# Two sets of raw expert-weight buffers, and expert 0's split moved into the last projection block

**Profiler page.** One profiled execution on the slowest core, in us unless ns is written; L12 is line 12 of the kernel. 1 busy time (PEld: TensorE's weight loads), 2 busy tenths in 40 slices (PEclk: granted clock), 3 DMA queues, 4 the chain that ended last, 5 costly groups with the idle time before them and its releaser, 6 DMA issues.

```text
span 1673.0 us, 20227 instructions
## 1 busy us (share of the span) xinstructions
PE 1499.4 (90%) x7374; PEld 1182.7 (71%) x7374; DVE 1003.0 (60%) x1183; ACT 680.5 (41%) x662; POOL 421.2 (25%) x560
## 2 busy tenths in 40 slices
PE   3999799689889999999999996799998999899993
PEld 3788789688889999999998885554454554454541
DVE  3678965996977834433334434766665665665624
ACT  4322133113223223322233225576666666666641
POOL 1297999900694000000000001111111111111100
PEclk9999899989999999999999998799999999999997
DMA  6323233243233434544444444699999999999955
GB/s 179 76 76 102 76 107 100 71 125 104 76 111 117 124 122 121 205 123 126 125 126 151 145 170 161 238 391 384 384 373 374 370 382 370 364 379 381 371 202 231
DMA packets 167231, 343.50 MB, mean 205 GB/s; under 512 B 25442, under 2 KB 112674, under 8 KB 155256
## 3 DMA queue, kind: packets, MB, share of 16 engines
q1 hardware_dynamic: 154672, 321.80, 55.0%
q0 software_dynamic: 5632, 15.96, 2.6%
q10 hardware_dynamic: 6872, 4.99, 1.0%
HBM read 336.89 MB, written 20.50 MB: 214 GB/s over the span
## 4 chain that ended last, share of the span: by engine, by line
PE 44%; DMA 25%; DVE 23%; ACT 5%; issue 2%; ACTq 0%; POOL 0%; DVEq 0%; SPq 0%; POOLq 0%
PE PS L978 30%; DMA mraw_b<-w_up 23%; PE PS L1093 7%; DVE mLg L1720 4%; DVE spL L1289 4%; ACT mHg L794 3%; DVE st L380 2%; DVE st L381 2%; DVE cw L377 2%; DVE cw L379 2%; PE PS L1201 1%; PE PS L939 1%; PE PS L1181 1%; PE PS L995 1%; ACT spH L598 1%
## 5 line engine op out<-in xcount | busy, mean ns | idle before, releaser
L978 PE MATMUL PS<-uHL,spH 128*128 128x384 f32 (+1 forms) x1984 | 529.5, 349 | 43.0 <-DVE spL L1289 42.0
L978 PEld LDWEIGHTS PS<-uHL,spH 128*128 128x128 f32 x1984 | 370.5, 193 | 59.9 <-issue 45.1
L1289 DVE TENSOR_TENSOR spL<-raw,spH 128x2048 fp32r<-128x2048 f32 x100 | 234.8, 2348 | 282.2 <-ACT spH L598 280.9
L598 ACT ACTIVATE spH<-raw 128x2048 fp32r<-128x2048 f32 x100 | 191.3, 1913 | 430.3 <-PE PS L978 339.2
L978 PE MATMUL PS<-uHL,spL 128*128 128x384 f32 (+1 forms) x992 | 342.9, 346 | 0.0
L1181 PE MATMUL PS<-mHg,xT 128*128 128x512 f32 x512 | 212.0, 414 | 38.0 <-DVE mLg L1720 38.0
L1201 PE MATMUL PS<-mraw_b,aT 128*68 128x512 f32 x512 | 228.3, 599 | 2.0 <-ACT aT L807 2.0
L1720 DVE TENSOR_TENSOR mLg<-mraw_b,mHg 128x2048 fp32r<-128x2048 f32 x64 | 146.3, 2291 | 136.0 <-ACT mHg L794 136.0
L1181 PE MATMUL PS<-mLg,xT 128*64 128x512 f32 x512 | 206.6, 403 | 0.0
L978 PEld LDWEIGHTS PS<-uHL,spL 128*128 128x128 f32 x992 | 192.1, 194 | 0.1
L1720 DVE TENSOR_TENSOR mLg<-mraw_a,mHg 128x2048 fp32r<-128x2048 f32 x64 | 143.9, 2288 | 61.6 <-ACT mHg L794 61.1
(11 more groups left out here) (324 smaller groups left out, 1724.0 us busy)
## 6 DMA issues: line engine op xcount, KB each, us to landing
raw<-w_in SPq DMA_DIRECT2D x64, 1024.0 KB, 5.8
mraw_b<-w_down SPq DMA_DIRECT2D x64, 1024.0 KB, 11.9
mraw_a<-w_gate SPq DMA_DIRECT2D x32, 1024.0 KB, 12.1
mraw_a<-w_up SPq DMA_DIRECT2D x32, 1024.0 KB, 12.6
mraw_b<-w_gate SPq DMA_DIRECT2D x32, 1024.0 KB, 13.2
mraw_b<-w_up SPq DMA_DIRECT2D x32, 1024.0 KB, 13.5
raw<-w_o SPq DMA_DIRECT2D x16, 1024.0 KB, 5.0
raw<-w_conv_out SPq DMA_DIRECT2D x8, 1024.0 KB, 5.4
```

What stands on the lines that cost most here:

```text
L598: act.activation(spH[:, s, :], raw[:, s, :], ACT.Copy).then_inc(hi_done, 1)
L978: ins = pe.matmul(PS[:, b + m, 0:rhs.shape[3]], PT[w][:, s, k * UW + m * P:k * UW + (m + 1) * P], rhs[:, a, k0 + k, :], start=first and k ...
L1289: dve.tensor_tensor(spL[:, s, :], raw[:, s, :], spH[:, s, :].bitcast(F32), ALU.subtract).then_inc(lo_done, 1)
```

**Timings so far.**

| what | before |
|---|---|
| median of three runs | 1,675.97 us |
| profiled execution, its own time | 1,674.7 us |
| its span | 1,673.0 us |
| TensorE matmuls busy | 1,499.4 us, 90% |
| VectorE busy | 1,003.0 us, 60% |
| ScalarE busy | 680.5 us, 41% |
| GpSimd busy | 421.2 us, 25% |
| HBM read, written | 336.89 MB, 20.50 MB |
| chain that ended last | TensorE 44%, DMA 25%, VectorE 23% of the span |

**Task.**

```python
h = h + merged @ w_o                     # the last projection block
v = rmsnorm(h, norm2)
# hier_moe(v):
pg, gi = top_k(softmax(v @ w_coarse), 1)             # one of 4 groups
vals, ei = top_k(fine logits of group gi, 2)         # two of its 8 experts
gates = one_hot(gi * 8 + ei) weighted by softmax(vals) * pg
hg = einsum('td,edf->tef', v, w_gate)                # 32 x 2048 x 256
hu = einsum('td,edf->tef', v, w_up)                  # 32 x 2048 x 256
act = silu(hg) * hu * gates
h = h + einsum('tef,efd->td', act, w_down)           # 32 x 256 x 2048
y = rmsnorm(h, final_norm)
```

**Modification.** The raw buffers become twelve: two for each of the six roles, chosen by the expert's parity. The new ones lie over memory that is dead by then, and many small tiles of the routing move to make room. The loads of an expert now wait for the split or use of the expert two before. Expert 0's four gate and up units are all requested before the last w_o block ends, expert 1's first two and expert 0's down units behind it, and six or more further units once v is stored. ScalarE copies expert 0's units during the last block, VectorE splits the first there and the other three right behind the slot table. VectorE also copies expert 0's gather index, which GpSimd did. The matmul of the slot scales moves behind expert 0's gate and up, and the tables for the overflow case move behind the loop. The arithmetic is the same.

```diff
+MPAR = 2
...
-        mraw = [mraw_a[:, x, :] for x in range(2)] + [mraw_b[:, x, :] for x in range(4)]
+        mraw_c = at("mraw_c", a_ct, [P, 2, UNIT])
+        mraw_d = at("mraw_d", a_y, [P, 4, UNIT])
+        mraw = ([mraw_a[:, 0, :], mraw_a[:, 1, :], mraw_c[:, 0, :], mraw_c[:, 1, :], mraw_b[:, 0, :], mraw_b[:, 1, :]],
+                [mraw_b[:, 2, :], mraw_b[:, 3, :], mraw_d[:, 2, :], mraw_d[:, 3, :], mraw_d[:, 0, :], mraw_d[:, 1, :]])
...
-            def load_g(e, i):
+            def load_g(e, x, i):
                 src = (w_up_v if i % 2 else w_gate_v)[e][i // 2]
-                ge(sp, mlo, 4 * (e - 1) + i + 1)
-                sp.dma_start(mraw[i].rearrange("p (i m) -> p i m", i=2), src).then_inc(m_in[i], 16)
-            def load_d(e, k):
-                ge(sp, dn_done if k else dn_half, e)
-                sp.dma_start(mraw[4 + k], w_down_v[e][:, k, :]).then_inc(m_in[4 + k], 16)
+                ge(sp, mlo, 4 * (e - 2) + i + 1)
+                sp.dma_start(mraw[x][i].rearrange("p (i m) -> p i m", i=2), src).then_inc(m_in[x][i], 16)
+            def load_d(e, x, k):
+                ge(sp, dn_done if k else dn_half, e - 1)
+                sp.dma_start(mraw[x][4 + k], w_down_v[e][:, k, :]).then_inc(m_in[x][4 + k], 16)
             sp.wait_ge(ml_done, 4)
             for i in range(2):
-                load_g(0, i)
+                load_g(0, 0, i)
+            sp.wait_ge(y_done, KH)
+            load_g(0, 0, 2)
+            sp.wait_ge(gel_done, KH)
+            sp.wait_ge(out_in, 16 * 10)
+            load_g(0, 0, 3)
             sp.wait_ge(res_done, NOB)
-            for i in range(2, 4):
-                load_g(0, i)
+            for i in range(2):
+                load_g(1, 1, i)
             for k in range(2):
-                load_d(0, k)
-            for e in range(1, 3):
-                for i in range(4):
-                    load_g(e, i)
-            with sp.Fori(2, NE - 1) as e:
-                for i in range(2):
-                    load_g(e + 1, i)
-                for k in range(2):
-                    load_d(e - 1, k)
-                for i in range(2, 4):
-                    load_g(e + 1, i)
+                load_d(0, 0, k)
+            sp.wait_ge(htr, 4 * NOB)
+            sp.wait_ge(v_out, 16 * NOB)
+            for i in range(2, 4):
+                load_g(1, 1, i)
+            for k in range(2):
+                load_d(1, 1, k)
+            for i in range(4):
+                load_g(2, 0, i)
+            def pair(n):
+                for x in range(2):
+                    e = 2 * n + x
+                    for i in range(4):
+                        load_g(e + 1, 1 - x, i)
+                    for k in range(2):
+                        load_d(e, x, k)
+            with sp.Fori(1, NE // 2 - 1) as n:
+                pair(n)
...
+            def mhi_(e, x, i):
+                act.wait_ge(m_in[x][i], (e - x) * 8 + 16)
+                if isinstance(e, int) and e == 0:
+                    act.wait_ge(*((lo_done, n_wo + NOB * NOU) if i < 2 else (unit_used, n_wo + NOB * NOU - 3 + i)))
...
                 if i == NOB * NOU - 2:
+                    for x in range(2):
+                        mhi_(0, 0, x)
                     act.wait_ge(res_done, NOB - 1)
                     squares(0, 0, SQ1)
+                    mhi_(0, 0, 2)
+            mhi_(0, 0, 3)
...
-            for i in range(4):
-                mhi_(0, i)
             act.wait_ge(h_rs, 1)
             act.activation(stat[0:TQ, 2, 0:Q], stat[0:TQ, 1, 0:Q], ACT.Sqrt).then_inc(a_in_, 1)
+            xh(0)
             act.wait_ge(r_arg, 1)
...
             xt_(0)
-            pe.wait_ge(etg_done, 1)
-            for m in range(2 * Q):
...
-            ins.then_inc(gsl_done, 1)
             pe.wait_ge(pad_done, 4)
-            body(0, True, False)
+            gate_up(0)
+            xt_(1)
+            scales()
+            body(1, 1, False)
...
+                if i == NOB * NOU - 1:
+                    dve.wait_ge(unit_used, n_wo + NOB * NOU - 1)
+                    mlo_(0, 0, 0)
...
+            dve.wait_ge(sl_done, 1)
+            dve.tensor_copy(idg[0:C, :], slots[0:C, 0, 0:1]).then_inc(ix_done, 1)
...
-            for i in range(2):
-                mlo_(0, i)
+            for i in range(1, 4):
+                mlo_(0, 0, i)
+            xl(0)
             dve.wait_ge(a_in_, QX + 1)
...
-            xl(0)
             dve.wait_ge(gsl_done, 1)
             dve.tensor_copy(sct[0:C, :, :].rearrange("p e v -> p (e v)"), PS[0:C, 7, 0:2 * NE]).then_inc(sct_done, 1)
-            for i in range(2, 4):
-                mlo_(0, i)
...
             def gather_e(e):
-                ge(pool, xg_in, e * 16)
-                pool.tensor_copy(idg[0:C, :], slots[0:C, e, 0:1]).then_inc(ix_done, 1)
+                if not isinstance(e, int) or e:
+                    pool.wait_ge(xg_in, e * 16)
+                    pool.tensor_copy(idg[0:C, :], slots[0:C, e, 0:1]).then_inc(ix_done, 1)
```

More of the change, by code:

```diff
@@ L197, in build @@
         g2b = at("g2b", a_w + 4 * TB, [P, D])
-        a_k = a_w + 4 * TB + D * 4
+        a_y = a_h + D * 4
+        a_k = a_y + 4 * UB
+        assert a_k >= a_w + 4 * TB + D * 4
         SQ1 = D * 3 // 4
@@ L204, in build @@
         mraw_b = at("mraw_b", 8 * UB, [P, 4, UNIT])
-        mraw = [mraw_a[:, x, :] for x in range(2)] + [mraw_b[:, x, :] for x in range(4)]
+        mraw_c = at("mraw_c", a_ct, [P, 2, UNIT])
+        mraw_d = at("mraw_d", a_y, [P, 4, UNIT])
+        assert a_ct + UB >= a_end
+        mraw = ([mraw_a[:, 0, :], mraw_a[:, 1, :], mraw_c[:, 0, :], mraw_c[:, 1, :], mraw_b[:, 0, :], mraw_b[:, 1, :]],
+                [mraw_b[:, 2, :], mraw_b[:, 3, :], mraw_d[:, 2, :], mraw_d[:, 3, :], mraw_d[:, 0, :], mraw_d[:, 1, :]])
         xg = at("xg", a_m + 2 * UB, [P, D])
@@ L214, in build @@
         assert C <= XL
[L215 to L229, removed]
+        xT = at("xT", a_k + 1024, [P, KD, P], F32R)
+        gu = work[:, 0:2 * DE]
+        sg = work[:, 2 * DE:3 * DE]
+        act_ = at("act_", 12 * UB, [P, DE])
+        aT = at("aT", 12 * UB + 1024, [P, 2, CM])
+        assert 12 * UB + 2048 <= a_m and 3 * DE <= D * 3 // 8
+        idg = at("idg", a_k, [P, 1], U32)
+        ids = at("ids", a_k + 32, [P, 1], U32)
+        scl = at("scl", a_k + 64, [P, 2])
+        trow = at("trow", a_k + 96, [P, Q, 2], U32)
+        tval = at("tval", a_k + 128, [P, Q, 2, 4], U32)
+        tokf = at("tokf", a_k + 224, [P, Q])
+        tok1 = at("tok1", a_k + 256, [P, Q])
+        tok2 = at("tok2", a_k + 288, [P, 2, Q])
+        wk = at("wk", a_k + 320, [P, 2, Q])
+        flag = at("flag", a_k + 352, [P, 1], I32)
+        slots = at("slots", a_k + 512, [P, NE, 2], U32)
+        sct = at("sct", a_k + 768, [P, NE, 2])
+        wr = at("wr", a_k + 1024, [P, KD, NR])
         rt = lambda name, off, shape, dt=F32: at(name, 6 * UB + off, shape, dt)
         assert 6 * UB >= a_u
-        lg = rt("lg", 0, [P, Q, NR])
+        fin_f = fin[:, :, :, :].rearrange("p c b s -> p (c b s)")
+        etog = fin_f[:, 0:4 * Q * NE].rearrange("p (k q e v) -> p k q e v", k=2, q=Q, v=2)
+        lg = fin_f[:, 4 * Q * NE:4 * Q * NE + Q * NR].rearrange("p (q n) -> p q n", q=Q)
+        a_f = a_m + 2 * UB + D * 4
         cmin = rt("cmin", 1024, [P, Q, NEG])
@@ L236, in build @@
         lfg = rt("lfg", 2816, [P, Q, EPG])
-        v8 = rt("v8", 3072, [P, Q, 8])
+        v8 = at("v8", a_f + 832, [P, Q, 8])
+        assert a_f + 928 <= a_t
         j8 = rt("j8", 3328, [P, Q, 8], U32)
         oh4 = rt("oh4", 3584, [P, Q, NEG])
-        rs = at("rs", a_k + 1152 + KD * P * 4, [P, 24, Q])
-        ek = rt("ek", 5120, [P, 2, Q, NE])
+        rs = at("rs", a_k + 1024 + KD * P * 4, [P, 24, Q])
+        assert a_k + 1024 + KD * P * 4 + 96 * Q <= a_ct
+        ek = at("ek", a_f, [P, 2, Q, NE])
         esum = rt("esum", 6400, [P, Q, NE], BF16)
         ep = rt("ep", 7168, [P, 2, Q, NE])
[L244 to L249, removed]
+        cex = at("cex", a_f + 768, [P, Q, NEG])
         lst = rt("lst", 9216, [P, P], BF16)
@@ L253, in build @@
         iota_c = rt("iota_c", 10560, [P, C])
-        oc = rt("oc", 10784, [P, 2, Q, C])
-        etog = rt("etog", 12512, [P, 2, Q, NE, 2])
+        oc = init[:, :, :, :].rearrange("p c s b -> p (c s b)")[:, 0:2 * Q * C].rearrange("p (k q c) -> p k q c", k=2, q=Q)
         etok = etog
@@ L331, in build @@
         sc_out = sem("sc_out")
-        m_in = [sem(f"m_in{s}") for s in range(MRAW)]
+        m_in = [[sem(f"m_in{x}_{s}") for s in range(MRAW)] for x in range(MPAR)]
         mhi, mlo = sem("mhi"), sem("mlo")
@@ L531, in _ @@
-            with sp.Fori(2, NE - 1) as e:
-                for i in range(2):
-                    load_g(e + 1, i)
-                for k in range(2):
-                    load_d(e - 1, k)
-                for i in range(2, 4):
-                    load_g(e + 1, i)
-            for e in range(NE - 2, NE):
-                for k in range(2):
-                    load_d(e, k)
+                load_d(1, 1, k)
```

(108 more changed lines are left out.)

**Predicted.** The prediction took the expert loop to be bound by weight transfers at 377 GB/s. About 24 us of earlier stream, less some 5 us with full buffers, gave net about 19 us: 1657 us, range 1646 to 1665.

**Outcome.** New time over old: 1.0024, so close to no change.

The changed kernel took 1,679.43 us (median of 20 runs, 1,674.17 to 1,683.23), the kernel before 1,675.38 us beside it. The ratio is 1.0024, with an interval of 1.0015 to 1.0033: slower by about 4 us, where some 19 us of gain were forecast. The profiled execution has a span of 1,675.8 us against 1,673.0.

The account below looks back on a forecast made before the run.

Parts of the forecast that it names:

- head start of 24 us of stream: Before the steady expert loop: earlier weight requests win back about 24 us of stream lost or idle there.
- the first step that failed: Near 1063 to 1070 us: full buffers wait for VectorE's split of expert 1, costing some 5 us of stream.
- The index copy: Before the first gather: GpSimd's 3.32 us copy goes, advancing TensorE but not the stream; counted as nothing.
- The second step that failed: Expert loop to the end: the stream's early lead carries through, the tail stays; net about 19 us.
- The loop is bound by the stream: Expert loop, about 1100 to 1600 us: weight transfers take 17.7 us per expert, TensorE alone near 16 us.
- The rival of the prediction: Each of 32 experts: deeper weight queue delays gathers, TensorE waits 1 us each, ending near 1689 us; slower 0.06.
- All buffers were full when the prediction said: Start of the expert loop: all twelve buffers estimated full near 1063 us.

**Why the prediction was wrong.**

**Main cause: the change starts the expert loop 9.4 us later, and the weight stream, with every buffer full, waits for the loop.** The prediction counted a head start of 24 us of stream and took 5 us off for the time in which all buffers are full: it let the next request leave near 1070 us and the stream run at full rate from there. This term is the first step that failed. Measured, the stream moved 122 GB/s from 1060 to 1080 us and 243 from 1080 to 1100; against 377 that is 7.8 MB, or 21 us lost, not 5. The next unit could be asked for only at 1075.15 us, when VectorE had split expert 1's first unit, and after four units the queue waited again, until 1093.84 us. TensorE's pass over expert 1 began at 1079.21 us, before the change at 1069.81. With two orders put back (ScalarE's copies of expert 0's last units behind the routing's inputs; slot scales before expert 0's gate and up) and every early request kept, it began at 1071.13 and the kernel took 1,670.81 us, 8.6 us less than the changed kernel and 0.9967 (0.9956 to 0.9978) of the kernel before. So the rest of the change, the double set of buffers with it, does gain a little; two orders that came with it took it away. Even then the term was not 5 us: with 271 and 240 GB/s in the same two stretches the stream lost 13 us, because after the early units it goes at the pace at which the loop frees buffers.

**Where the 9.4 us come from.** The prediction placed the loop's start without following what the moved work does to the routing. The first gather (GpSimd's fetch of expert 0's tokens, which the loop waits for) landed at 1056.44 us, before the change at 1050.59: 5.9 us, in two parts. With the two orders put back it landed 2.5 us earlier (1053.89 us), with the eight early units held until it had landed 3.3 us earlier (1053.14), with both at 1050.61. From its landing to expert 1's pass it took 22.8 us, before the change 19.2: another 3.6.

The first part: the gather is issued later than the store of v allows. ScalarE's copies stood ahead of the copies of h that TensorE needs for the logits. The changed kernel's ScalarE and TensorE timelines:

```profile
1023.73 1.89 ACT L806 ACTIVATE mHg<-mraw_c 128x2048 fp32r<-128x2048 f32 x1
1025.53 0.47 ACT L790 ACTIVATE hT<-PS 128x384 f32<-128x384 f32 x1
1025.90 1.90 ACT L806 ACTIVATE mHg<-mraw_c 128x2048 fp32r<-128x2048 f32 x1
1027.70 1.62 ACT L790 ACTIVATE hT<-PS 128x384 f32<-128x384 f32 x4
```

```profile
1026.05 0.86 PE L1142 MATMUL PS<-wr,hT 128*128 128x36 f32 x6 [1.94 <-ACT hT L790]
...
1028.49 5.17 PE L1142 MATMUL PS<-wr,hT 128*128 128x36 f32 x24
```

The last 24 logit matmuls end at 1033.7 us, before the change at 1030.2. Of these 3.5 us the longer wait for ScalarE is 1.3 (1.94 against 0.64); most of the rest is that the 24 ran at a granted clock of 0.50 and not 1.00 (5.17 us against 2.77), which another execution behind the same wait did not show (last section). So what the order alone costs here is not settled. The slot table, which the gather needs, is written at 1042.6 us; with the copies moved back, at 1039.5. The gather then left at 1041.8 instead of 1044.2 us, because the store of v (landed near 1040.7 us) had become the later of the two.

The second part: the gather shares the DMA engines with eight units of weights. It took 12.24 us, and 9.38 us with the eight units held until it had landed (12.07 and 8.94 us with the orders put back). The Trainium skill, "DMA: Bandwidth & Descriptors", section "Queues, rings and completion order", says that an engine takes packets from its queues in turn. The trace agrees as far as it goes: the gather lost 2.9 us beside eight units, not the time of all eight. With the orders put back, holding the units gained 2.0 us at the loop's start and nothing measurable at the end (ratios 0.9968 with them held, 0.9967 without).

The 3.6 us behind the landing: with the orders put back, landing to pass took 17.2 us, not 22.8. In the changed kernel the routing weights stand behind expert 0's token copies, the scale matmuls behind its gate and up, and VectorE's next split behind both: VectorE stood idle for 7.8 us until these matmuls ended.

**The index copy.** The prediction said that 3.32 us of GpSimd's index copy leave the path to the first gather. They did not. The two GpSimd timelines, before and after:

```profile
1040.53 3.31 POOL L1920 COPY idg<-slots 52x1 uint32<-52x1 uint32 x1 [9.49 <-DMA vbuf<-xt]
1044.89 1.08 POOL L1907 DMA_INDIRECT xg<-vbuf,idg  x1 [1.06 <-issue]
1050.65 0.18 POOL L1920 COPY idg<-slots 52x1 uint32<-52x1 uint32 x1 [4.67 <-DMA xg<-vbuf,idg]
```

```profile
1044.20 6.39 POOL L1948 DMA_INDIRECT xg<-vbuf,idg  x1 [9.70 <-issue]
...
1059.95 1.02 POOL L1948 DMA_INDIRECT xg<-vbuf,idg  x1 [3.28 <-PE PS L1201]
```

The copy cost 3.31 us only the first time, and 0.18 the next. With it gone, the first indirect DMA took 6.39 us, where it had taken 1.08; the next took 1.02. A first-time cost moved from one instruction to the other. With both orders put back and the early units held, the gather again followed the store of v at once and had no weights beside it; it landed at 1050.61 us, in the kernel before, with the copy, at 1050.59.

**The second step that failed: a lead of the stream is not kept.** The prediction took every microsecond of lead at the start for one at the end. With both orders put back and the early units held, the stream was 6.1 MB ahead by 1200 us, or 16 us, near the 19 that were forecast. Yet the second half of the last expert's gate and up began only 4.7 us earlier (1600.46 against 1605.15 us). The changed kernel itself was 5.4 us ahead by 1200 us and 4.7 us behind there (1609.85 us); with the orders put back alone it went from 13.7 to 1.4 us ahead. So 10 to 12 us are given back in the loop each time. The weights and tokens moved from 1200 to 1580 us, and the first matmul of that last half, each for the changed kernel and then the kernel before:

```profile
DMA packets 32400, 140.98 MB, mean 371 GB/s; under 512 B 4419, under 2 KB 4419, under 8 KB 25967
DMA packets 32868, 142.58 MB, mean 375 GB/s; under 512 B 4469, under 2 KB 4469, under 8 KB 26462
```

```profile
1609.85 0.50 PE L1212 MATMUL PS<-mHg,xT 128*128 128x512 f32 x1 [0.81 <-DVE mLg L1696]
1605.15 0.50 PE L1181 MATMUL PS<-mHg,xT 128*128 128x512 f32 x1 [0.96 <-DVE mLg L1720]
```

Part of it is rate: 1.6 MB less in that stretch is 4 us; why the rate is lower stays open. Another part is bytes that have moved but completed no unit. By bytes the changed kernel is still 1 us ahead at 1580 us (2.0 MB less 1.6); by units landed it is 3.3 us behind (the 181st weight unit landed at 1583.5 us, before the change at 1580.2). That is 4 to 5 us, and the same count gives 6 us in each of the two runs with the orders put back. The last 1 us or so lies behind the landing. A unit landed 22 to 25 us after its request in the changed kernel and 12 to 14 us in the kernel before, so more units were under way at once; no run limited their number, so that this is the reason is argued, not shown. Down units requested between an expert's pairs of units made the kernel 6 us slower, and moving the second unit's split behind the SiLU did not bring the last half forward.

**The sum of the profiled execution.** Forecast, 19 us ahead. The late start left 5.4 us at 1200 us; the loop gave back 10.1; the end behind the last half was 1.9 us shorter. That leaves 2.8 us behind, which is the difference of the spans.

**What held.** The loop is bound by the stream from about 1210 us on; TensorE alone passes an expert in 16.0 us while full buffers last (1097.1, 1113.1, 1129.1 us and so on). The rival of the prediction, 1 us more in each expert's gather, did not occur: from 1200 to 1580 us the median gather took 8.2 us from issue to landing against 7.5, but TensorE waited for the split units (20.4 us in 19 waits) and not for the gather. All buffers were full when the prediction said, near 1063 us: the last early unit landed at 1064.0.

**What to carry to other kernels.**

More buffers let a stream run ahead only until they are full; after that it moves when the consumer frees one, so find the first instruction that frees a buffer and follow the whole chain up to it before counting a head start. Work moved into an earlier block is free only where its engine has nothing on the way to that first release: here two ScalarE copies of 1.9 us stood ahead of the routing, and a 0.8 us group of matmuls, put behind a block of 9.9 us, held up the split that frees the first buffer. And read a one-off long instruction beside its next execution (3.31 us, then 0.18) before counting it as saved.

**What the runs showed of the hardware.**

Behind the same short wait TensorE's clock fell in one execution and not in another. The changed kernel's logits waited 1.94 us for ScalarE, the kernel before's 0.64 us. The next rows are windows (span, busy us of the engines, TensorE clock, DMA share, GB/s): two of the changed kernel, then one of the run that only held the eight units until the first gather had landed, with its 24 logit matmuls:

```profile
1020.00:1024.00 4.00, 4.00 (x23) 3.32 (x22) 0.80 (x1) 3.94 (x7) 0.00 (x0) 1.00 0.00 0
...
1028.50:1033.60 5.10, 5.10 (x25) 5.03 (x24) 0.00 (x0) 4.19 (x10) 0.00 (x0) 0.50 1.04 421
```

```profile
1030.30:1033.30 3.00, 2.93 (x25) 2.75 (x24) 0.12 (x1) 2.94 (x9) 0.00 (x1) 1.00 1.03 425
```

```profile
1030.37 2.87 PE L1143 MATMUL PS<-wr,hT 128*128 128x36 f32 x24
```

In the changed kernel the granted clock is 1.00 (2.4 GHz) up to the wait and 0.50 (1.2 GHz) for the 24 logit matmuls behind it, which took 5.17 us; before the change they ran at 1.00 and took 2.77 us. The run with the units held has the same 1.94 us wait in the same place and stayed at 1.00: 2.87 us. So the wait alone does not decide it, and the profile of one execution can carry 2.4 us that the next does not.

GpSimd's first indirect DMA in this stretch took 6.39 us and the next 1.02 us. The Trainium skill, "GPSIMD Engine Reference", section "Instruction dispatch", gives about 6 us for the first call of a freshly loaded routine. The trace fits that in size (6.39 less 1.02 is 5.4 us), but it shows the cost as one long instruction, and split over a copy and a gather in the kernel before; no run here shows a load as such.

Requests can take time to issue. In the kernel before, with at most five units requested and not yet landed, no gate or up load took over 0.6 us to issue. In the changed kernel, with seven to nine under way, 65 of 95 took over 1 us; late in its loop (the DMA queue's timeline):

```profile
1572.13 3.20 SPq L524 DMA_DIRECT2D mraw_b<-w_gate  x1
1575.38 2.33 SPq L524 DMA_DIRECT2D mraw_b<-w_up  x1
1577.76 2.35 SPq L524 DMA_DIRECT2D mraw_d<-w_gate  x1
```

That is about the stream's own pace for one unit (1.05 MB at 371 GB/s is 2.8 us), as if the queue took a new unit only as fast as it finished one.
